# Prompt attention of a streaming encoder step: another order of the query tiles, and identity products on TensorE

## The edit

The tiles are taken in order, 0 to 7. The search work beside the first blocks is spread: one search step of the samples every 3 half-blocks instead of every 2, and one part of the masks every 2 half-blocks instead of every half-block. On TensorE, 12 products of the identity with itself are put ahead of the first block. Before the wait for the exponentials of each half-block of tiles 0, 1 and 2 stand 4 such products, and 2 in tile 3; they go to the bank that the following transposes overwrite, after the wait for that bank. Their results are used nowhere.

```diff
--- before.py
+++ after.py
@@ -2196,13 +2196,14 @@
     inv_rows, inv_of = idle("ap_inv_rows", [2 * GROUP, GROUP, P]), idle("ap_inv_of", [P, GROUP, P])
     sel_half = idle("ap_sel_half", [2 * GROUP, P])
     own_head = take("ap_own_head", [2 * GROUP, GROUP])
-    order = SEARCHED[1] + tuple(range(SEARCHED[1][0])) + SEARCHED[-1]
+    order = tuple(range(PT))
     turn_of = {t: n for n, t in enumerate(order)}
     blocks = [(t, j) for t in order for j in range(QB)]
     groups = [(t, p) for t in order for p in range(2)]
 
 
     LAG, TAIL, AHEAD = 2, GROUP, QB - 2
+    FILL = (4, 4, 4, 2, 0, 0, 0, 0)
     score_pieces, turn_pieces = [], []
     for t, j in blocks:
         at = sum(len(p) for p in score_pieces)
@@ -2220,7 +2221,7 @@
     def value_parts(t, part):
         return [c for c in range(t + 1) if max(0, c - 1) == part]
 
-    SIGN_STEP, first_sample = 2, env["sample_steps"]
+    SIGN_STEP, first_sample = 3, env["sample_steps"]
     settled = SIGN_STEP * (BITS - first_sample)
 
     with ExitStack() as ctx:
@@ -2289,7 +2290,18 @@
                     i = pe.matmul(outs[half], q_hi[rows[half], j, :], k_lo[(rows[half], *keys)], start=False, stop=True)
                 i.then_inc(qk_done, 1)
 
+            def keep_busy(count):
+                for _ in range(count):
+                    pe.matmul(tr[0][:, 0:P], const["ident"][:, :], const["ident"][:, :], start=True, stop=True)
+
             def turn(n, half):
+                fill = FILL[blocks[n][0]]
+                k = turn_pieces[2 * n + half][0][0]
+                if fill and k >= 2:
+                    pe.wait_ge(turned_out, k - 1)
+                if fill:
+                    for _ in range(fill):
+                        pe.matmul(tr[k % 2][:, 0:P], const["ident"][:, :], const["ident"][:, :], start=True, stop=True)
                 pe.wait_ge(exped, 2 * n + half + 1)
                 for k, a, e in turn_pieces[2 * n + half]:
                     if k >= 2:
@@ -2324,6 +2336,7 @@
                 pe.matmul(ib[:, :], sel_half[:, :], inv_rows[:, :, :].rearrange("r j t -> r (j t)"), start=True, stop=True)\
                     .then_inc(inv_done, 1)
 
+            keep_busy(12)
             for n in range(len(blocks) + LAG + TAIL):
                 m = n - LAG
                 for half in range(2):
@@ -2418,8 +2431,8 @@
                     search_p.finish_part(dve, score, mask_p[:, mask_at(t):mask_at(t + 1)], ties_p[:, 0:score.shape[1]], m, part - 2)
 
             PROMPT_PARTS = [(m, part) for m in range(2) for part in range(2 + Search.PARTS)]
-            finish_at = max(settled, len(PROMPT_PARTS)) + 2
-            assert finish_at + FINISH_PARTS <= 2 * blocks.index((0, 0))
+            finish_at = settled + 2 * len(PROMPT_PARTS) + 2
+            assert finish_at + 2 * FINISH_PARTS <= 2 * blocks.index((SEARCHED[-1][0], 0))
             for p in range(2):
                 dve.wait_ge(k_hi_set, p + 1)
                 dve.tensor_tensor(k_lo[:, p, 0:T_PROMPT], k_sb[:, p, 0:T_PROMPT], k_hi[:, p].bitcast(F32), ALU.subtract).then_inc(k_lo_set, 1)
@@ -2475,10 +2488,12 @@
                     step, at = divmod(u, SIGN_STEP)
                     if at == SIGN_STEP - 1 and step < BITS - first_sample:
                         decide_samples(dve, env, first_sample + step)
-                    if 0 <= u - 1 < len(PROMPT_PARTS):
-                        finish_prompt(*PROMPT_PARTS[u - 1])
-                    if 0 <= u - finish_at < FINISH_PARTS:
-                        finish_samples(u - finish_at)
+                    part, at = divmod(u - 1, 2)
+                    if at == 0 and 0 <= part < len(PROMPT_PARTS):
+                        finish_prompt(*PROMPT_PARTS[part])
+                    part, at = divmod(u - finish_at, 2)
+                    if at == 0 and 0 <= part < FINISH_PARTS:
+                        finish_samples(part)
             dve.drain()
```

## The computation

```python
admissible = key_chunk[None, :] <= (pb // CHUNK)[:, None]
score = jnp.einsum('bth,bths->bts', wb, jax.nn.relu(dots))
score = jnp.where(admissible[None], score, -jnp.inf)
sel_val, sel_idx = lax.top_k(score, n_sel)
valid = sel_val > -jnp.inf
...
logits = jnp.einsum('btkgd,btskd->btkgs', qg, kg) * scale
logits = jnp.where(valid[:, :, None, None, :], logits, -jnp.inf)
p = jax.nn.softmax(logits, axis=-1)
o = jnp.einsum('btkgs,btskd->btkgd', p, vg)
```

## Where the time went without the edit

| | before |
|---|---|
| median of 3 runs | 3557.12 us (3546.12 to 3557.51) |
| profiled execution, its own time | 3555.6 us |
| its span in the profile | 3553.9 us |
| TensorE (PE) busy | 3318.5 us, 93% |
| VectorE (DVE) busy | 2117.5 us, 60% |
| ScalarE (ACT) busy | 1177.5 us, 33% |
| GpSimd (POOL) busy | 249.2 us, 7% |
| mean granted clock of TensorE | 0.95 |

### One profiled run, no edit

One profiled execution on the slowest core, in us unless ns is written; L12 is line 12 of the kernel. 1 busy time (PEld: TensorE's weight loads), 2 busy tenths in 40 slices (PEclk: granted clock), 3 DMA queues, 4 the chain that ended last, 5 costly groups with the idle time before them and its releaser, 6 DMA issues. The chain is left out here.

```text
span 3553.9 us, 49609 instructions
## 1 busy us (share of the span) xinstructions
PE 3318.5 (93%) x19332; PEld 3022.3 (85%) x19332; DVE 2117.5 (60%) x3933; ACT 1177.5 (33%) x1970; POOL 249.2 (7%) x368
## 2 busy tenths in 40 slices
PE   5999999979999999999788968998998999999998
PEld 4999999979999999998645954456798999999997
DVE  5677777765555455556788677563335555555546
ACT  4443333341111111114338766774423111111113
POOL 3000000010000000001100011100020000000002
PEclk8999999979999999999669978999999999999999
DMA  2111111101111111112012210016611111111111
GB/s 96 43 44 48 43 44 48 43 22 52 37 42 42 42 48 42 36 45 91 16 36 78 95 46 13 25 37 218 244 51 39 36 48 36 54 36 42 42 42 68
DMA packets 58589, 196.41 MB, mean 55 GB/s; under 512 B 7225, under 2 KB 23617, under 8 KB 53761
## 3 DMA queue, kind: packets, MB, share of 16 engines
q1 hardware_dynamic: 54224, 172.64, 15.2%
q0 software_dynamic: 4144, 20.71, 1.5%
HBM read 170.84 MB, written 22.49 MB: 54 GB/s over the span
## 5 line engine op out<-in xcount | busy, mean ns | idle before, releaser
L321 PE MATMUL ff1lin<-ff1h_hi,ff1w_hi 128*128 128x384 f32 x1056 | 354.7, 336 | 7.3 <-DVE ff1w_lo L315 6.0
L321 PE MATMUL ff0lin<-ff0h_hi,ff0w_hi 128*128 128x384 f32 x1056 | 354.5, 336 | 4.4 <-DVE ff0w_lo L315 4.4
L323 PE MATMUL ff0lin<-ff0h_hi,ff0w_lo 128*128 128x384 f32 x1056 | 353.9, 335 | 0.0
L322 PE MATMUL ff0lin<-ff0h_lo,ff0w_hi 128*128 128x384 f32 x1056 | 353.9, 335 | 0.0
L322 PE MATMUL ff1lin<-ff1h_lo,ff1w_hi 128*128 128x384 f32 x1056 | 353.8, 335 | 0.0
L323 PE MATMUL ff1lin<-ff1h_hi,ff1w_lo 128*128 128x384 f32 x1056 | 353.8, 335 | 0.0
L321 PE MATMUL hg_lin<-hg_h_hi,hg_w_hi 128*128 128x384 f32 x768 | 266.1, 346 | 15.8 <-POOL hg_h_lo L165 14.4
L322 PE MATMUL hg_lin<-hg_h_lo,hg_w_hi 128*128 128x384 f32 x768 | 259.0, 337 | 0.0
L323 PE MATMUL hg_lin<-hg_h_hi,hg_w_lo 128*128 128x384 f32 x768 | 258.9, 337 | 0.0
L321 PEld LDWEIGHTS ff1lin<-ff1h_hi,ff1w_hi 128*128 128x128 f32 x1056 | 199.0, 188 | 9.3 <-DVE ff1w_lo L315 6.6
L321 PEld LDWEIGHTS ff0lin<-ff0h_hi,ff0w_hi 128*128 128x128 f32 x1056 | 199.2, 189 | 4.8 <-DVE ff0w_lo L315 4.7
(11 more groups left out here) (431 smaller groups left out, 7509.6 us busy)
## 6 DMA issues: line engine op xcount, KB each, us to landing
ff_raw<-in_weights SPq DMA_DIRECT2D x132, 512.0 KB, 3.6
hg_raw<-in_weights SPq DMA_DIRECT2D x40, 512.0 KB, 3.6
as_keys<-in_cache_k SPq DMA_DIRECT2D x16, 1024.0 KB, 5.9
as_vals<-in_cache_v SPq DMA_DIRECT2D x8, 2048.0 KB, 12.2
se_keys<-in_cache_ki SPq DMA_DIRECT2D x8, 1024.0 KB, 4.9
pb_raw<-in_weights SPq DMA_DIRECT2D x12, 512.0 KB, 3.6
x<-in_x SPq DMA_DIRECT2D x3, 1536.0 KB, 7.5
x_keep<-x POOLq DMA_DIRECT2D x1, 4608.0 KB, 17.8
```

What stands on the lines that cost most here:

```text
L321: pe.matmul(out, w_hi, x_hi, start=start, stop=False)
L322: pe.matmul(out, w_hi, x_lo, start=False, stop=False)
L323: return pe.matmul(out, w_lo, x_hi, start=False, stop=stop)
```

## Timing with the edit

Change in run time: +0.26%.

The changed kernel takes 3562.82 us, median of 9 runs (3554.47 to 3566.06), against 3554.86 us before: ratio 1.0026, 95% interval 1.0016 to 1.0036. The ratio is taken over all runs; the quotient of the medians is 1.0022. Beside the experiments further down the kernel before was run again and took 3557.2 us (21 runs; 3556.4 us in 13 runs beside the last experiment), and their ratios go by those runs. TensorE's busy time rose by 26 us in the profiled executions (3318.5 to 3344.5); the mean granted clock rose too, from 0.95 to 0.959.

What follows compares the result with a forecast made beforehand. The prediction saw TensorE starved by the search in tiles 4 and 5, 89% busy in tiles 0 to 3 and the bound in 6 and 7. Its terms, -25 + 24 + 12 = +11 us on 3557, gave 3568 us, range 3538 to 3600.

Steps and rivals of the forecast that it cites:

- The step that tiles 4 and 5 would lose 25 us: Prompt attention, tiles 4 and 5: moved later, they fall from about 107.5 us to some 82, removing 25 us.
- The step that the search beside the small blocks, those of tiles 0 to 3, costs 24 us: Tiles 0 to 3: sign passes and prompt masks move beside small blocks, little hides, adding 24 us.
- The step that 12 us of the products are exposed, in tiles 2 and 3, and the rest hides in tiles 0 and 1: Tiles 0 to 3: most products hide in tiles 0 and 1; 96 in tiles 2 and 3 take 16 us, 12 counted.
- That a product could show as two records and cost twice a transpose: Products on TensorE: a plain float32 product may be two records and cost twice the 0.17 us of a transpose.
- The way to the other side: Tiles 0 to 5: fill hides, clock 1.0 through tiles 0 to 3; about 100 us, then 80; 3536 us; faster 0.26.
- The prediction's fear that the first tiles would stay at 0.5 with the products in front of them: First tiles: the clock may stay at 0.5 with the fill in front, costing 20 to 30 us more.
- The start: Start of the prompt attention: TensorE's 17.5 us wait for k_lo stays.

Runs made afterwards that it cites:

- the last experiment: The changed kernel without any identity products and with the search as dense as before, leaving the new order alone: 3552.69 us, ratio 0.9996 to the kernel before.

## Looking back

### Why the prediction was right

**The outcome and its main cause.** The kernel became slower by 8.0 us, ratio 1.0026 (1.0016 to 1.0036), because of the identity products. The same kernel without them takes 3548.0 us, faster than before (ratio 0.9975, 0.9965 to 0.9985). The products cost 14.8 us of the kernel's time (3562.8 - 3548.0) and 17.4 us of the eight tiles (304.4 - 287.0). With the new order and the search kept dense they cost about as much: 3567.6 us with them, 3552.7 without. The new order and the spread search together bring about 9 us against the 3557.2 us that the kernel before took beside those runs.

The prediction was 3568 us, and its direction was right. It gave 0.47 to slower, 0.27 to the same and 0.26 to faster; what was measured is slower, but by so little that it lies close to the second. That the size came so near is in part luck. The sum was -25 us for tiles 4 and 5, +24 for the search beside the small blocks and +12 for the products, +11 together. In the tiles the runs give -34.8, +25.1 and +17.4, and +2.0 in tile 6, which the sum leaves out: +9.7. A gain taken 10 us too small made up for a price taken 5 us too low.

**The step that tiles 4 and 5 would lose 25 us** had the right direction and was too small: 35.3 us (111.4 to 76.1). Before, they were put at 107.5 us, a window that ends 5 us before tile 0's first exponential. After, they were taken as 5 us a block plus the rest of the sample search, 82 us. But five of the seven parts of the sample mask had run before tile 4's first exponential, and the 16 blocks took 4.8 us each. TensorE is busy 72.7 of these 76.1 us. Whether the clock (0.66 and 0.79 before, 0.95 and 1.00 after) or the absence of search work frees more of it was not separated.

**The step that the search beside the small blocks, those of tiles 0 to 3, costs 24 us** held. With the search spread and no products, tiles 0 to 3 take 122.5 us against 97.4 before, 25.1 more. The place was partly wrong: 12.5 us lie in tiles 0 and 1 and 12.6 in tile 3. There the sample mask's VectorE parts, over 2064 elements each, stand in front of the block's maxima. The changed kernel at the change from tile 3 to tile 4, first VectorE (a part of 4.57 us, the first piece of a block's scores, another part of 2.37 us, and only then the block's maximum), then ScalarE (an exponential before which it idled 4.87 us for that maximum):

```profile
2229.08 4.57 DVE L1882 TENSOR_TENSOR_SCAN score_s<-ap_ties 128x2064 f32<-128x2064 bf16 x1
2233.83 0.69 DVE L2449 CUSTOM_DVE_ANT_0 ap_probs<-ap_bank,mask_p 128x512 f32<-128x512 f32 x1 [0.18 <-issue]
...
2235.06 2.37 DVE L1885 SCALAR_TENSOR_TENSOR ap_ties<-score_s,ss_need,ap_ties 128x2064 bf16<-128x2064 f32 x1
...
2238.59 0.15 DVE L2458 TENSOR_SCALAR ap_neg_max<-ap_part_max 128x1 f32<-128x1 f32 x1
```

```profile
2238.78 0.83 ACT L2398 ACTIVATE ap_probs<-ap_probs,ap_neg_max 128x640 f32<-128x640 f32 x1 [4.87 <-DVE ap_neg_max L2458]
```

With the search kept dense, so that this mask is finished in tile 1, tile 3 takes 28.9 us without products, as before.

**The step that 12 us of the products are exposed, in tiles 2 and 3, and the rest hides in tiles 0 and 1** held in its place and nearly in its size: tile 2 pays 10.8 us (34.7 against 23.9 without them), tile 3 3.0, tiles 0 and 1 1.2 and 2.9. But it reached its 12 us by two errors that work against each other: each product was put at 0.17 us, so that the 96 of tiles 2 and 3 were 16 us, and three quarters of that was counted. The 224 products took 67.0 us of TensorE, 0.30 each, so those 96 are an estimated 29 us, of which about half showed (13.8 us). That a product could show as two records and cost twice a transpose, named in the prediction as a doubt, is what happened: 448 records, and 0.30 us against 0.15 for a transpose (87.4 us for 576).

Tiles 0 and 1 hide most of the products. In tile 0 ScalarE and VectorE set the pace: without products TensorE stands 14.6 of its 28.7 us for an exponential. Where no search lies beside these tiles (the products added to the kernel before, nothing else changed) they cost 33.3 us in tiles 0 to 3, and the kernel takes 3586.2 us.

**The way to the other side**, the products holding the clock at 1.0 and hiding altogether, with tiles 0 to 3 at 100 us and tiles 4 and 5 at 80 (3536 us; its own terms give 3535), came true nearly in the clock (0.89, 1.00, 1.00 and 0.96 in tiles 0 to 3) and in tiles 4 and 5 (76 us), and failed in tiles 0 to 3 (140 us). The granted clock of tile 0 rose from 0.50, the level of 1.2 GHz, without products to 0.89 with them, that of tile 1 from 0.68 to 1.00. Neither got faster: 28.7 to 29.9 us and 28.4 to 31.3. Each of these differences is what the clock gave less what the products took. In tile 0 the clock had little to give: at 0.50 ScalarE waited 0.6 us for TensorE and VectorE 1.9 us. In tile 1 these waits were 4.0 and 4.7 us, and how much the clock gave there was not separated.

The Trainium skill, "TensorE: Matmul & The Clock Gate", section "Terms", puts the loss of throttled time at that time multiplied by (1 - K/N), where K/N is the share of clock pulses that pass. By that figure tile 0 without products, 28.7 us at half clock, would lose an estimated 14 us to the clock. The trace does not agree: ScalarE and VectorE together waited 2.5 us for TensorE in that tile, and at 0.89, with the products, it took 29.9 us.

The prediction's fear that the first tiles would stay at 0.5 with the products in front of them did not come true.

**The start**, where TensorE waits for the low part of the keys before the first scores, was said to stay. It did: from the last product of the phase before to the first exponential is 21.5 us before, 21.4 with the 12 early products, 21.3 without any.

### What to carry to other kernels

Before you fill an engine's waits to hold its clock, look at how long the other engines wait for it: here, in tile 0 at half clock, ScalarE and VectorE waited 2.5 us of 28.7, so a faster clock had little to give back. A fill put at a fixed place in the program is paid where no wait stands there, as in tile 2 (10.8 us), so price it by a run of the kernel without it. Moving side work to other blocks moved its cost with it: the order alone gave tiles 4 and 5 37 us and took as much from others. What the change gained came with spreading the side work thinner, 7 us of the tiles and about 5 of the kernel's time (at the edge of what the runs tell apart), and that had a price of its own, since the longest VectorE parts then fell into another tile.

### What the runs showed of the hardware

Tile 0 beside the search took 28.7 us at a granted clock of 0.50 and, with the products, 29.9 us at 0.89. The float32 products of 128 columns by 128 are two records each on TensorE (448 for 224), and four of them in a row took 1.16 us at a clock of 1.0, 0.29 us each; three transposes of the same shape are three records and took 0.49 us, 0.16 each.
